# Summing the conditioning vectors over partitions: turns with VectorE sums, or TensorE products with a column of ones

### What does this kernel compute?

```python
c_act = jax.nn.silu(c)
mod = c_act @ w_ada[l] + b_ada[l]
sh1, sc1, g1, sh2, sc2, g2 = [t[:, None, :] for t in jnp.split(mod, 6, axis=-1)]
h = rms_norm(x, norm1_gain[l]) * (1.0 + sc1) + sh1
x = x + g1 * token_mixer(h, w_in[l], conv_w[l], q_gain[l], k_gain[l], sink[l], w_o[l])
h = rms_norm(x, norm2_gain[l]) * (1.0 + sc2) + sh2
x = x + g2 * conv_ffn(h, w_up[l], ffn_conv_w[l], ffn_conv_b[l], w_down[l])
```

### What was edited?

Each turned block is replaced by a matmul with the accumulator's block as the stationary operand and one column of ones as the moving one; it writes one PSUM column that holds the sums. The VectorE sums are gone, and the addition of the bias reads PSUM directly. The eight blocks of a later vector now go in one step in place of two steps of four, at slot 1 of a head group in place of slots 0 and 2, and the counts of uses of the shared bank are renumbered.

```diff
-        ADA_TURN = (0, 2)
+        ADA_TURN = 1
...
-            return (0, 2, 6, 10)[q] + u
-
-        def ada_use(c, a):
-            return (4, 8, 12, 14)[c] + a
+            return (0, 2, 5, 8)[q] + u
+
+        def ada_use(c):
+            return (4, 7, 10, 11)[c]
...
                 for f in range(4):
-                    mm = pe.transpose(bank[OB][:, f * P:(f + 1) * P], acc0[:, f * P:(f + 1) * P], ident[:, :])
+                    mm = pe.matmul(bank[OB][:, f:f + 1], acc0[:, f * P:(f + 1) * P], ones[:, 0:1], start=True, stop=True)
                 mm.then_inc(red_done, 1)
...
-            def ada_turn(c, a):
+            def ada_turn(c):
 
                 pe.wait_ge(ada_done, (c + 1) * (KT - 1))
-                pe.wait_ge(m_free, ada_use(c, a))
-                for f in range(HT):
-                    mm = pe.transpose(bank[MB][:, f * P:(f + 1) * P],
-                                      acc[:, (a * HT + f) * P:(a * HT + f + 1) * P], ident[:, :])
+                pe.wait_ge(m_free, ada_use(c))
+                for f in range(KT):
+                    mm = pe.matmul(bank[MB][:, f:f + 1], acc[:, f * P:(f + 1) * P], ones[:, 0:1], start=True, stop=True)
                 mm.then_inc(mod_done, 1)
...
-                    if g and slot in ADA_TURN:
-                        ada_turn(g - 1, ADA_TURN.index(slot))
+                    if g and slot == ADA_TURN:
+                        ada_turn(g - 1)
...
             for n in range(1, D // PC - 1):
-                ada_turn(KV - 1, n - 1)
+                if n == 1:
+                    ada_turn(KV - 1)
                 pair(None, 0, P_WO + n, WO_BANK[2 * n:2 * n + 2], wo_parts)
-            pe.wait_ge(m_free, ada_use(KV - 1, 1) + 1)
+            pe.wait_ge(m_free, ada_use(KV - 1) + 1)
...
                 sums = bank[OB][:, 0:4].rearrange("p (s u) -> p s u", s=2)
-                steps.link(dve.tensor_reduce(bank[OB][:, 0:4], bank[OB][:, :].rearrange("p (f n) -> p f n", n=P),
-                                             AX.X, ADD))
...
-            def ada_sums(c, a):
-
-                dve.wait_ge(mod_done, 2 * c + a + 1)
-                dve.tensor_reduce(st[:, 7, a * HT:(a + 1) * HT],
-                                  bank[MB][:, :].rearrange("p (f n) -> p f n", n=P), AX.X, ADD).then_inc(m_free, 1)
-                if a:
-                    dve.wait_ge(m_free, ada_use(c, 1) + 1)
-                    steps.link(dve.tensor_tensor(mod[:, (c + 2) * KT:(c + 3) * KT], st[:, 7, 0:KT],
-                                                 par[:, PA_B + (c + 2) * KT:PA_B + (c + 3) * KT], ADD))
+            def ada_sums(c):
+
+                dve.wait_ge(mod_done, c + 1)
+                dve.tensor_tensor(mod[:, (c + 2) * KT:(c + 3) * KT], bank[MB][:, 0:KT],
+                                  par[:, PA_B + (c + 2) * KT:PA_B + (c + 3) * KT], ADD).then_inc(m_free, 1)
...
-                    if g and slot in ADA_TURN:
-                        ada_sums(g - 1, ADA_TURN.index(slot))
+                    if g and slot == ADA_TURN:
+                        ada_sums(g - 1)
...
-                if f in (1, 3):
-                    ada_sums(KV - 1, f // 2)
+                if f == 1:
+                    ada_sums(KV - 1)
```

### Where does the old version spend its time?

One profiled execution on the slowest core, in us unless ns is written; L12 is line 12 of the kernel. 1 busy time (PEld: TensorE's weight loads), 2 busy tenths in 40 slices (PEclk: granted clock), 3 DMA queues, 4 the chain that ended last, 5 costly groups with the idle time before them and its releaser, 6 DMA issues.

```text
span 797.7 us, 10383 instructions
## 1 busy us (share of the span) xinstructions
PE 771.5 (97%) x3709; PEld 642.1 (80%) x3709; DVE 513.9 (64%) x722; ACT 374.1 (47%) x664; POOL 376.8 (47%) x225
## 2 busy tenths in 40 slices
PE   3899999999999999999999999999999999999997
PEld 3687887788888888878889988888888888888886
DVE  5856886677657776787448699888888898000000
ACT  7664667554754565455444454334444333222220
POOL 1775234435443544445862255455544455444440
PEclk9999999999999999999999999999999999999999
DMA  8945072434343343334232133322333321223411
GB/s 302 385 137 199 12 218 74 157 106 168 97 157 106 128 138 127 133 109 159 90 99 76 53 106 105 105 77 81 105 105 105 105 100 58 94 92 119 132 55 38
DMA packets 83280, 96.03 MB, mean 120 GB/s; under 512 B 2675, under 2 KB 77611, under 8 KB 83243
## 3 DMA queue, kind: packets, MB, share of 16 engines
q1 hardware_dynamic: 79018, 93.44, 34.6%
q10 hardware_dynamic: 4224, 2.10, 0.8%
HBM read 93.43 MB, written 2.10 MB: 120 GB/s over the span
## 4 chain that ended last, share of the span: by engine, by line
PE 84%; DVE 8%; ACT 3%; issue 2%; DMA 2%; POOL 1%; SPq 0%; DVEq 0%; ACTq 0%
PE bank L845 25%; PE bank L847 25%; PE bank L846 25%; PE bank L985 2%; PE bank L1013 2%; DMA ada<-in_w_ada_dram 2%; PE bank L996 2%; DVE bank L1216 1%; DVE pt_lo L1366 1%; DVE acc L1304 1%; POOL w_lo L464 1%; DVE prob L1345 1%; ACT q_st L644 1%; DVE sm L1352 1%; ACT pt_hi L696 0%
## 5 line engine op out<-in xcount | busy, mean ns | idle before, releaser
L845 PE MATMUL bank<-h_hi,w_hi 128*128 128x512 f32 (+1 forms) x760 | 293.6, 386 | 0.0
L846 PE MATMUL bank<-h_lo,w_hi 128*128 128x512 f32 (+1 forms) x760 | 291.3, 383 | 0.0
L847 PE MATMUL bank<-h_hi,w_lo 128*128 128x512 f32 (+1 forms) x760 | 291.1, 383 | 0.0
L457 POOL TENSOR_TENSOR w_lo<-w_raw,w_hi 128x1024 fp32r<-128x1024 f32 x74 | 190.1, 2589 | 188.1 <-ACT w_hi L554 188.1
L464 POOL TENSOR_TENSOR w_lo<-w_raw,w_hi 128x512 fp32r<-128x512 f32 x92 | 130.2, 1438 | 177.3 <-ACT w_hi L554 173.1
L554 ACT ACTIVATE w_hi<-w_raw 128x1024 fp32r<-128x1024 f32 x120 | 122.5, 1052 | 97.6 <-PE bank L847 97.5
L847 PEld LDWEIGHTS bank<-h_hi,w_lo 128*128 128x128 f32 x760 | 142.8, 188 | 28.7
L845 PEld LDWEIGHTS bank<-h_hi,w_hi 128*128 128x128 f32 x760 | 142.9, 188 | 26.9
L846 PEld LDWEIGHTS bank<-h_lo,w_hi 128*128 128x128 f32 x760 | 142.9, 188 | 26.3
L845 PE MATMUL bank<-g_hi,w_hi 128*128 128x512 f32 x176 | 69.2, 393 | 0.0
L847 PE MATMUL bank<-g_hi,w_lo 128*128 128x512 f32 x176 | 68.6, 390 | 0.0
(11 more groups left out here) (187 smaller groups left out, 1056.1 us busy)
## 6 DMA issues: line engine op xcount, KB each, us to landing
w_raw<-in_w_in_dram SPq DMA_DIRECT2D x23, 1024.0 KB, 5.1
w_raw<-in_w_up_dram SPq DMA_DIRECT2D x21, 1024.0 KB, 4.9
ada<-in_w_ada_dram SPq DMA_DIRECT2D x32, 512.0 KB, 5.8
ada<-in_w_ada_dram SPq DMA_DIRECT2D x32, 256.0 KB, 6.4
w_raw<-in_w_down_dram SPq DMA_DIRECT2D x8, 1024.0 KB, 4.7
w_raw<-in_w_o_dram SPq DMA_DIRECT2D x4, 1024.0 KB, 4.9
w_raw<-in_w_down_dram SPq DMA_DIRECT2D x4, 768.0 KB, 4.4
x_nat<-in_x_dram SPq DMA_DIRECT2D x4, 512.0 KB, 5.2
```

What stands on the lines that cost most here:

```text
L457: pool.tensor_tensor(lo_of(n, u), raw(n)[:, :, u * P:(u + 1) * P], hi_of(n, u), SUB).then_inc(lo_ready, 1)
L845: pe.matmul(dst, w_h, rhs_hi, start=first, stop=False)
L846: pe.matmul(dst, w_h, rhs_lo, start=False, stop=False)
L847: return pe.matmul(dst, w_l, rhs_hi, start=False, stop=last)
```

### What were the times without the change?

| what | value |
|---|---|
| median of 3 runs | 800.89 us (799.8 to 802.23) |
| the profiled execution | 799.81 us, span 797.7 us |
| PE (TensorE matmul) busy | 771.5 us, 97% of the span |
| PEld (TensorE weight load) busy | 642.1 us, 80% |
| DVE (VectorE) busy | 513.9 us, 64% |
| ACT (ScalarE), POOL (GpSimd) busy | 374.1 us, 376.8 us |
| granted TensorE clock | 0.998 of full speed |

### What was predicted before the run?

TensorE, busy 97% of the span, was taken to bound nearly everything but the opening. Terms +2.9 +1.1 -0.7 -0.5 gave +2.8 us, or about -1 us with half-price records; leaning above the middle gave 802.2 us, range 798.3 to 805.0.

### Faster or slower?

New time over old: 1.0051, so slower.

| what | before | after |
|---|---|---|
| median of 10 runs each | 801.3 us | 806.36 us |
| ratio | | 1.0051, 95% interval 1.0038 to 1.0065 |
| the profiled execution | 799.81 us, span 797.7 us | 806.28 us, span 804.1 us |
| PE (TensorE matmul) | 771.5 us, 3709 records | 779.0 us, 3757 records |
| DVE (VectorE) | 513.9 us | 506.5 us |

The kernel became slower by about half a per cent: VectorE lost 7.4 us of work, TensorE gained 7.5 us. The profiled execution of the kernel before is the fastest of its ten, 1.5 us under their median, and that of the kernel after lies at its median, so the two traces lie 6.5 us apart where the medians lie 5.06 us apart. The ratio of 1.0051 is 4.1 us of 801.3 us, less than the difference of the medians; so the loss is known as 4 to 5 us. 48 records more are 32 for the later vectors (64 in place of 32) and 16 for the opening (32 in place of 16).

A forecast was written before the change was run, and what follows sets the result against it.

The forecast's parts named there:

- TensorE bounds the kernel where the change acts, so work taken from VectorE is worth little there: Nearly everywhere but the opening: TensorE busy 97% of the span, VectorE 64%; the eight later sums removed give only 0.5 us.
- A narrow fp32 product is two records, and each loads its weights: Opening and later vectors: each one-column fp32 product becomes two matmul records with 128x128 weight loads; a turn is one.
- Each record costs as much as a turn, 0.09 us, so a later vector costs 0.7 us more: Four later vectors in TensorE's stream: sixteen records take 1.44 us for 0.72, four times, 2.9 us in all.
- Somewhat above the middle between this and records at half the price of a turn: Whole kernel: a forecast of 802.2 us, leaning between +2.8 us and about -1 us.
- the case in which records set the price: Whole kernel: +2.9 us later vectors, +1.1 opening records, -0.7 opening sum, -0.5 VectorE queues; +2.8 us.
- a case that no row supported: Whole kernel: a one-column record costs half a turn, giving about -1 us.
- 0.5 us back from shorter VectorE queues: Later vectors: eight VectorE sums of 0.68 us go, and shorter queues on VectorE give back 0.5 us.
- 0.7 us back from the VectorE sum in the opening, against 1.1 us for the records there: Opening: the second round's sum at 28.81 lies on the chain, 0.7 us back; records add 0.36 us three times.
- The clock: TensorE's granted clock, in the opening and later: the prediction had no term for it.

### Why was the prediction wrong?

The prediction was 802.2 us with a range up to 805.0 us; the kernel took 806.36 us. It leaned to no change and the kernel became slower.

The main cause, as the runs show it, is the price of the fp32 products of the four later vectors in TensorE's stream: sixteen records of 0.106 us where eight turns of 0.09 us were, about 2.9 us in all. With the opening's clock held up by filler work in both, products for these vectors took 804.91 us and turns 801.99 us, 2.9 us apart, clear of the noise. Without the filler work the same pair lies 1.5 us apart (806.36 and 804.85 us), with overlapping intervals. The traces bear this out: after the opening, the changed kernel took 741.3 us and the kernel before 738.6 us; with the accumulators rounded to fp32r, so that each product was one record, it was 738.4 us.

The rest was lost in the opening, in part to TensorE's clock. The kernel with products there and turns for the later vectors took 804.85 us as it stood, 2.5 us over the kernel before beside it (802.33 us), and 801.99 us with twenty turns put into the idle stretch, which held the clock in the profile. The two losses do not simply add up. In the changed kernel the same filling took the time from 806.36 to 804.91 us, 1.4 us, and the intervals overlap. And with turns put back in the opening and products for the later vectors alone, the kernel took 807.48 us, 5.2 us over the kernel before, and its opening fell to half clock as well. So some 2.9 us are shown for the later records where the clock is held; that the rest, one to two of the 4 to 5 us, comes from the opening's products and not from falls of the clock that come without them is not shown.

Point by point:

- *TensorE bounds the kernel where the change acts, so work taken from VectorE is worth little there.* Right: VectorE lost 7.4 us of busy time and the kernel was slower.
- *A narrow fp32 product is two records, and each loads its weights.* Right: the trace shows 64 records where 32 turns were for the later vectors.
- *Each record costs as much as a turn, 0.09 us, so a later vector costs 0.7 us more.* The mechanism held, the size was low: 0.106 us a record, 1.70 us a vector, and 1.84 us at the first; 0.98 to 1.12 us more than the turns, some 4 us in all where 2.9 us were expected.
- *Somewhat above the middle between this and records at half the price of a turn.* This step failed first. No record here was cheaper than a turn: one column took the same 1.70 us for sixteen records as 64 columns did. For the case in which records set the price the prediction had +2.8 us, about 803.7 us from the 800.89 us before, and then averaged it, down to 802.2 us, with a case that no row supported. Even the full sum falls 2.7 us short, and that is the opening's part more than the records': the prediction had +2.4 us for the later vectors, where 2.9 us were measured, and +0.4 us for the opening, where the products there alone cost 2.5 us.
- *0.5 us back from shorter VectorE queues.* The size was near, for another reason. In the traces TensorE's wait of 1.23 us for VectorE in the kernel before (the line below) vanished, and another, at 422 us, grew from 0.30 to 0.75 us. The first was not won by VectorE's shorter queue alone: with one record for each product TensorE came earlier and again waited 0.89 us there. So some 4 us of records came out as 2.7 us after the opening.

```profile
148.87 0.86 PE L985 MATMUL bank<-k_st,q_st 128*128 128x256 f32 x4 [1.23 <-DVE prob L1345]
```

- *0.7 us back from the VectorE sum in the opening, against 1.1 us for the records there.* Where the clock held, the opening ended at 56.5 us against 55.6 us: 0.9 us lost. The 0.7 us were too much by the trace of the kernel before: at the place where the VectorE sum lay on the chain, TensorE had waited only 0.33 us for VectorE (the line below), and with the products there it no longer waited. Its waits for the conditioning accumulators fell from 1.2 to 0.8 us in all.

```profile
37.27 0.63 PE L874 MATMUL bank<-ident,acc 128*128 128x128 f32 x4 [0.33 <-DVE acc L1216]
```

- *The clock.* The prediction put nothing for it, as the profile of the kernel before shows full speed throughout; this is the second step that failed. In the changed kernel's profile the granted clock fell to half between 25.2 and 28.8 us, and the matmuls there took 3.64 us in place of 2.04 us. TensorE had finished the narrow products at 20.9 us and waited until 23.97 us; in the kernel before it turned until 19.5 us and waited until 22.16 us, and the clock held.

How far the products are to blame for the fall in the opening stays open. For them speaks that with products in the opening alone ten of ten runs had a mean granted clock of 0.996 or less, of the kernel before 16 of 43. Against them speaks that with turns in the opening and products for the later vectors it was four of four, and that the one trace of that kernel has the fall in the opening (a later fall there lowers the mean too). And in the profiles that fell, TensorE was slow before it reached any changed instruction: the fp32 product ahead of them took 2.04 us in three, against 1.10 us in the kernel before; in the fourth, with one record for each later product, it took 1.24 us, and the granted clock read 0.50 behind it, from 17 to 19 us. Of the three filled profiles, two had the quick start of the kernel before; the third, with 64 columns of ones, had the slow one (2.05 us) and still did not fall. The filling was not tried in the kernel before, so how much it would win there is open.

The Trainium skill, in "TensorE: Matmul & The Clock Gate", part 1, says that "the default state is throttled, and activity releases the throttle", and that the same kernel varies from run to run in how many matmuls run at the lower clock. The traces agree for the opening: in four profiles the fall came in or behind an idle stretch, in the three with the stretch filled there was none, and the same fp32 product took 1.10 us in some executions and 2.04 us in others.

### What carries over to other kernels?

A matmul with one moving column is not a small matmul: here 64 columns took no longer than one, so count records and weight loads, not columns, and ask of fp32 how many records one instruction becomes. Work moved from an engine with slack to the engine that bounds the stretch is paid there, less only the waits of that engine that it swallows: here some 4 us of records came out as 2.7 us. Where TensorE waits for some microseconds ahead of dense work, look at the granted clock behind the wait in several executions: a few turns into an unused bank, 2.4 us of work in a wait that had to pass anyway, were worth 2.9 us here in the kernel with turns for the later vectors; in the changed kernel 1.4 us, within the noise.

### What did the runs show of the hardware that was not expected?

- The granted clock fell to half although TensorE was recorded as busy all through: in two of the three profiles that have sixteen one-column records at each later vector, it read 0.50 a few microseconds after the records of the first of these vectors (which start at 147.75 and 151.02 us), with a PE busy share of 1.00 in every stretch around. In those two the rest after the opening took 742.5 and 742.8 us; in the third, with no fall there, 741.3 us. The Trainium skill, in "TensorE: Matmul & The Clock Gate", part 1, has the throttle follow how busy TensorE has recently been; here the clock fell in stretches with a busy share of 1.00, and the measurement decides. Why it came after the first vector and not after the other three is open.
- Sixteen records took 1.70 us to the next matmul with one moving column and with 64. One turn of 128 columns took 0.09 us and one fp32 product of a single column 0.21 us, 2.4 times as long. The Trainium skill, in "TensorE: Matmul & The Clock Gate", section "Terms", calls the transpose mode four times faster for fp32; no run here puts the two beside each other at one width.
